# Norm scalings behind residual additions, four banks for the down projection, the last token tile in halves

**Profiler page.** One profiled execution on the slowest core, in us unless ns is written; L12 is line 12 of the kernel. 1 busy time (PEld: TensorE's weight loads), 2 busy tenths in 40 slices (PEclk: granted clock), 3 DMA queues, 4 the chain that ended last, 5 costly groups with the idle time before them and its releaser, 6 DMA issues.

```text
span 1879.6 us, 25437 instructions; the slowest of 8 cores (1850.9 to 1879.6 us)
## 1 busy us (share of the span) xinstructions
PE 1709.8 (91%) x8318; PEld 770.3 (41%) x8484; DVE 765.1 (41%) x1228; ACT 639.6 (34%) x1056; POOL 160.0 (9%) x307
## 2 busy tenths in 40 slices
PE   5999999999888898889989987799989999999986
PEld 1444444443334444434434433243334444444432
DVE  3324124223546676544644546344332331332244
ACT  6210110113335676565574555312331001101132
POOL 2000010100013334100000000000000000010000
PEclk9999999999989999999999998788889999999998
DMA  9320343511230001221221222621005132232012
GB/s 239 51 46 14 60 70 65 79 23 46 90 73 12 7 2 24 40 40 32 37 34 29 51 40 35 196 42 26 1 8 82 29 51 34 35 52 39 12 59 121
DMA packets 27776, 95.16 MB, mean 51 GB/s; under 512 B 3200, under 2 KB 3328, under 8 KB 24832
## 3 DMA queue, kind: packets, MB, share of 16 engines
q0 software_dynamic: 23472, 65.19, 20.8%
q1 hardware_dynamic: 4176, 28.34, 4.2%
HBM read 133.52 MB, written 16.78 MB: 80 GB/s over the span
## 4 chain that ended last, share of the span: by engine, by line
PE 78%; ACT 7%; DVE 6%; issue 5%; DMA 2%; POOL 1%; DVEq 0%; ACTq 0%; POOLq 0%
PE bank L321 77%; ACT s_fin L327 2%; ACT L327 1%; DVE s_xnT L333 1%; DVE s_hT L333 1%; DVE s_yatt L330 1%; DMA s_wm<-wmB 1%; PE bank L324 1%; ACT s_lnv L327 1%; DMA s_hT<-xT 1%; ACT s_T L327 1%; DMA s_watt<-watt 1%; ACT s_sq L327 1%; DVE s_acc L330 1%; DVE s_tmp L330 0%
## 5 line engine op out<-in xcount | busy, mean ns | idle before, releaser
L321 PE MATMUL bank<-s_xnT,s_wgu 128*128 128x512 bf16 x2761 | 620.9, 383 | 9.4 <-DVE s_xnT L333 5.3
L321 PEld LDWEIGHTS bank<-s_xnT,s_wgu 128*128 128x128 bf16 x2816 | 277.1, 99 | 348.4 <-issue 31.9
L321 PE MATMUL bank<-s_actT,s_wd 128*128 128x512 bf16 x1379 | 322.0, 387 | 18.9 <-DVE s_hT L333 17.1
L327 ACT ACTIVATE s_sg<-bank 128x512 f32<-128x512 f32 x176 | 105.1, 597 | 654.7 <-PE bank L321 639.4
L330 DVE TENSOR_TENSOR s_actT<-s_sg,bank 128x512 bf16<-128x512 f32 x176 | 120.9, 688 | 467.1 <-PE bank L321 446.7
L321 PE MATMUL bank<-s_xnT,s_watt 128*128 128x512 bf16 x1113 | 279.2, 385 | 17.9 <-ACT s_kR L327 5.2
L333 DVE SCALAR_TENSOR_TENSOR s_hT<-bank,s_hT 128x512 f32<-128x512 f32 x224 | 154.0, 691 | 235.5 <-PE bank L321 231.1
L321 PEld LDWEIGHTS bank<-s_actT,s_wd 128*128 128x128 bf16 x1408 | 139.2, 99 | 184.8 <-issue 31.5
L321 PEld LDWEIGHTS bank<-s_xnT,s_watt 128*128 128x128 bf16 x1152 | 104.8, 98 | 140.9 <-issue 36.9
L321 PE MATMUL bank<-s_xnT,s_wm 128*128 128x512 bf16 x500 | 138.2, 413 | 22.6 <-ACT s_sA L327 16.0
L327 ACT ACTIVATE s_sq<-s_hT 128x512 bf16<-128x512 f32 x128 | 78.8, 626 | 194.0 <-DVE s_hT L333 176.4
(11 more groups left out here) (85 smaller groups left out, 1161.4 us busy)
## 6 DMA issues: line engine op xcount, KB each, us to landing
s_wgu<-wgu POOLq DMA_DIRECT2D x44, 512.0 KB, 5.1
s_wd<-wd POOLq DMA_DIRECT2D x44, 256.0 KB, 8.7
s_watt<-watt POOLq DMA_DIRECT2D x36, 256.0 KB, 3.8
hsp<-s_hT SPq DMA_DIRECT2D x4, 2048.0 KB, 7.0
s_hT<-hsp SPq DMA_DIRECT2D x4, 2048.0 KB, 18.6
outT<-s_hT SPq DMA_DIRECT2D x8, 1024.0 KB, 4.0
s_hT<-xT POOLq DMA_DIRECT2D x6, 1024.0 KB, 24.4
s_whg<-whg POOLq DMA_DIRECT2D x8, 512.0 KB, 17.8
```

The source lines that it names most:

```text
L321: P.op("pe", lambda h: h.matmul(out, lhsT=lhsT, rhs=rhs, start=start, stop=stop, skip_group_check=skip), reads, writes, mm_ns(n))
L327: P.op("act", lambda h: h.activation(out=out, in_=in_, func=func, **kw), reads, writes, act_ns(n))
```

**Timings so far.**

| | us |
|---|---|
| time, median of 3 (lowest) | 1865.03 (1861.93) |
| profiled execution: its time, span of its slowest core | 1881.11, 1879.6 |
| spans of the eight cores | 1850.9 to 1879.6 |
| PE busy | 1709.8 (91%) |
| DVE busy, ACT busy | 765.1 (41%), 639.6 (34%) |
| residual additions, `s_hT<-bank,s_hT`, x224 | 154.0 (691 ns each) |
| scalings, `s_xnT<-s_hT,s_vecs,bank`, x96 | 64.3 (743 ns each) |
| squares, `s_sq<-s_hT`, x128 | 78.8 (626 ns each) |

**Computes.**

```python
def _rmsnorm(x, gain):
    xf = x.astype(jnp.float32)
    xf = xf * lax.rsqrt(jnp.mean(xf * xf, axis=-1, keepdims=True) + EPS)
    return xf.astype(x.dtype) * gain

def _swiglu(x, w_gate_up, w_down):            # D_FF = 2816
    a, b = jnp.split(x @ w_gate_up, 2, axis=-1)
    return (jax.nn.silu(a) * b) @ w_down

...
    h = h + 0.5 * _swiglu(_rmsnorm(h, ffn1_norm[l]), ffn1_w_gate_up[l], ffn1_w_down[l])
    h = h + _mixer(_rmsnorm(h, mix_norm[l]), ...)   # HGRN2 + dilated attention + w_out
    h = h + 0.5 * _swiglu(_rmsnorm(h, ffn2_norm[l]), ffn2_w_gate_up[l], ffn2_w_down[l])
  return _rmsnorm(h, final_norm)
```

**Patch.** Three edits. (1) In the norms behind the first feed-forward block, the output projection and the second block, each scaling of the first three tiles gets 900 ns added to its key in the scheduler, so that a residual addition that is modelled to be ready soon after is committed ahead of it. (2) `down` of the last part takes banks 4, 5, 2 and 3 in turn in place of 4 and 5; the parts before keep two. (3) In the second feed-forward block the last token tile is done as two halves of 256 columns: down projection, addition, norm and store; an output store of a half takes rows of 256 elements. All modelled durations follow the width.

```diff
                     if self.chunk:
                         s.chunk = self.chunk
+                        s.extra, self.extra = self.extra, 0.0
...
-                key = self.start_of(s.chunk) + s.bias
+                key = self.start_of(s.chunk) + s.bias + s.extra
...
         def norm_stream(tag, gcol, inplace, after):
-            for tt in range(4):
+            for tt, lo, hi in ((0, 0, 512), (1, 0, 512), (2, 0, 512)) + (((3, 0, 256), (3, 256, 512)) if inplace else ((3, 0, 512),)):
+                n_ = hi - lo
                 for c in range(8):
...
-                    STT(o_, h_[:, tt, c, :], vecs[:, gcol + c:gcol + c + 1], banks[6][:], ALU.mult, ALU.mult,
-                        [hT_t[c][tt], bt[6], vecs_t], [ot], 745.0)
+                    STT(o_, h_[:, tt, c, lo:hi], vecs[:, gcol + c:gcol + c + 1], banks[6][:, 0:n_], ALU.mult, ALU.mult,
+                        [hT_t[c][tt], bt[6], vecs_t], [ot], 55.0 + n_ * 1.3)
+                    P.extra = 900.0 if tag != "0" and tt < 3 else 0.0
                     yield None
                     if inplace and c % 4 == 3:
-                        after(tt, c // 4)
+                        after(tt, c // 4, lo, hi)
...
-        def store(tt, q):
+        def store(tt, q, lo, hi):
...
-            def down(grp, m, tt):
+            def down(grp, m, tt, dbs, lo=0, hi=512):
                 n = len(grp)
-                db = 4 + cnt["d"] % 2
+                db = dbs[cnt["d"] % len(dbs)]
...
-                            yield from down(grp, m, tt)
+                            yield from down(grp, m, tt, (4, 5))
...
-                    for tt in range(4):
+                    for tt, lo, hi in ((0, 0, 512), (1, 0, 512), (2, 0, 512)) + (((3, 0, 256), (3, 256, 512)) if which else ((3, 0, 512),)):
                         for m in range(8):
-                            yield from down(grp, m, tt)
-                            P.events.add("h%s_%d_%d" % (htag, m, tt))
+                            yield from down(grp, m, tt, (4, 5, 2, 3), lo, hi)
+                            P.events.add("h%s_%d_%d_%d" % (htag, m, tt, lo))
```

More of the change, by code:

```diff
@@ L64, in __init__ @@
         self.done = False
+        self.extra = 0.0
 class Prog:
@@ L393, in load_x @@
                 for c in range(8):
-                    P.events.add("h0_%d_%d" % (c, tt))
+                    P.events.add("h0_%d_%d_0" % (c, tt))
         def norm_stream(tag, gcol, inplace, after):
-            for tt in range(4):
+            for tt, lo, hi in ((0, 0, 512), (1, 0, 512), (2, 0, 512)) + (((3, 0, 256), (3, 256, 512)) if inplace else ((3, 0, 512),)):
+                n_ = hi - lo
                 for c in range(8):
-                    yield "h%s_%d_%d" % (tag, c, tt)
+                    yield "h%s_%d_%d_%d" % (tag, c, tt, lo)
@@ L400, in norm_stream @@
                     h_ = box["hT"]
-                    ACT(sq[c % 2][:], h_[:, tt, c, :], AF.Square, [hT_t[c][tt]], [sq_t[c % 2]])
+                    ACT(sq[c % 2][:, 0:n_], h_[:, tt, c, lo:hi], AF.Square, [hT_t[c][tt]], [sq_t[c % 2]], n_)
                     yield None
-                    MM(banks[7][:], ones_bf[:], sq[c % 2][:], c == 0, c == 7, [sq_t[c % 2], ones_t], [bt[7]])
+                    MM(banks[7][:, 0:n_], ones_bf[:], sq[c % 2][:, 0:n_], c == 0, c == 7, [sq_t[c % 2], ones_t], [bt[7]], n_)
@@ L404, in norm_stream @@
                     yield None
-                ACT(lnv[:], banks[7][:], AF.Ln, [bt[7]], [lnv_t], scale=1.0 / D, bias=EPS)
+                ACT(lnv[:, 0:n_], banks[7][:, 0:n_], AF.Ln, [bt[7]], [lnv_t], n_, scale=1.0 / D, bias=EPS)
                 yield None
-                ACT(banks[6][:], lnv[:], AF.Exp, [lnv_t], [bt[6]], scale=-0.5)
+                ACT(banks[6][:, 0:n_], lnv[:, 0:n_], AF.Exp, [lnv_t], [bt[6]], n_, scale=-0.5)
                 yield None
                 for c in range(8):
-                    o_, ot = (h_[:, tt, c, :], hT_t[c][tt]) if inplace else (xnT[:, c, tsl(tt)], xn_t[c][tt])
-                    STT(o_, h_[:, tt, c, :], vecs[:, gcol + c:gcol + c + 1], banks[6][:], ALU.mult, ALU.mult,
-                        [hT_t[c][tt], bt[6], vecs_t], [ot], 745.0)
+                    o_, ot = (h_[:, tt, c, lo:hi], hT_t[c][tt]) if inplace else (xnT[:, c, tsl(tt)], xn_t[c][tt])
+                    STT(o_, h_[:, tt, c, lo:hi], vecs[:, gcol + c:gcol + c + 1], banks[6][:, 0:n_], ALU.mult, ALU.mult,
+                        [hT_t[c][tt], bt[6], vecs_t], [ot], 55.0 + n_ * 1.3)
+                    P.extra = 900.0 if tag != "0" and tt < 3 else 0.0
@@ L425, in spill @@
                 reads=[hT_t[c][tt] for c in range(8)], writes=[hsp_t[tt]])
-        out_ds = [P.dsem() for _ in range(8)]
-        def store(tt, q):
-            DMA("sp", outT_d[tt, :, q * 2048:(q + 1) * 2048], box["hT"][:, tt, q * 4:(q + 1) * 4, :].rearrange("p c t -> p (c t)"),
-                out_ds[tt * 2 + q], 1048576, reads=[hT_t[c][tt] for c in range(q * 4, (q + 1) * 4)])
+        out_ds = [P.dsem() for _ in range(10)]
+        def store(tt, q, lo, hi):
+            DMA("sp", outT_d[tt, :, q * 2048:(q + 1) * 2048].rearrange("p (c t) -> p c t", c=4)[:, :, lo:hi],
+                box["hT"][:, tt, q * 4:(q + 1) * 4, lo:hi],
+                out_ds[tt * 2 + q + (2 if lo else 0)], 2048 * (hi - lo), reads=[hT_t[c][tt] for c in range(q * 4, (q + 1) * 4)])
         ffn_box = {}
@@ L478, in gate_up @@
                 yield None
-            def down(grp, m, tt):
+            def down(grp, m, tt, dbs, lo=0, hi=512):
                 n = len(grp)
-                db = 4 + cnt["d"] % 2
+                db = dbs[cnt["d"] % len(dbs)]
                 cnt["d"] += 1
                 for jj in range(n):
-                    MM(banks[db][:], wd_sb[:, jj, m * 128:(m + 1) * 128], actT[:, jj, tsl(tt)], jj == 0, jj == n - 1,
-                       [wd_t[jj], act_t[jj][tt]], [bt[db]])
+                    MM(banks[db][:, 0:hi - lo], wd_sb[:, jj, m * 128:(m + 1) * 128], actT[:, jj, tt * 512 + lo:tt * 512 + hi], jj == 0, jj == n - 1,
+                       [wd_t[jj], act_t[jj][tt]], [bt[db]], hi - lo)
                 yield None
                 h_ = box["hT"]
-                STT(h_[:, tt, m, :], banks[db][:], 0.5, h_[:, tt, m, :], ALU.mult, ALU.add,
-                    [bt[db], hT_t[m][tt]], [hT_t[m][tt]], 690.0)
+                STT(h_[:, tt, m, lo:hi], banks[db][:, 0:hi - lo], 0.5, h_[:, tt, m, lo:hi], ALU.mult, ALU.add,
+                    [bt[db], hT_t[m][tt]], [hT_t[m][tt]], 30.0 + (hi - lo) * 1.29)
                 yield None
@@ L1068, in wout @@
                     yield None
-                    P.events.add("h2_%d_%d" % (m, tt))
+                    P.events.add("h2_%d_%d_0" % (m, tt))
             P.events.add("w_done")
```

**Outcome.** The edit saved 2.6% of the run time.

The changed kernel takes 1816.15 us (median; 1814.49 the lowest) against 1864.91 us before, measured in turn: a ratio of 0.974, 95% interval 0.972 to 0.976.

A forecast was written before the change was run, and what follows sets the result against it. TensorE was taken to set the time, the change acting on its idle time in three tails: 14 us, 9 us and 5 us sum to 28 us, 1865 to 1837 us, in 8 of 10 cases between 1820 and 1853.

The forecast's parts named there:

- all three stretches: Gains forecast for the second block, 14 us, the first block's tail, 9 us, and behind the output projection, 5 us.
- the drain at the end: After TensorE's last matmul of the second block's down projection, 13 us: taken as no shorter than before.
- The stretch behind the output projection: TensorE waits 3.67 us there for a normed tile and a burst holds the additions: 5 us to gain.
- The lag that I counted as a cost: Second block: delayed scalings put the norm behind, two tiles of it partly left when TensorE has ended.
- First block: Its tail has the 3.42 us stall twice and the mixer's projections wait for the norms: 9 us to gain.
- Second block: Three stalls at tile boundaries, about 4.8 us each, should go; drain no shorter: 14 us in all.
- The rest of the room: At the tile boundaries, the delay lets one scaling go between two additions; four banks give the remaining room.
- The way to the other side: Norm lag grows by tile, mixer and gate projections wait, two tiles drain, some 20 us: about 1875 us; slower by over 2%: 0.03.

**Why the prediction was wrong.**

**The main cause.** The gain comes from the delay of the norm scalings alone. In the kernel before, eight scalings run as one burst of 5.36 us, and the residual additions wait behind them; with the delay an addition runs between two scalings, so banks come free and squares are ready in time. With only the delay the kernel took 1811.5 us, against 1865.5 before and 1816.2 with all three edits; with the delay and four banks 1810.6; with four banks alone 1859.0. The direction was right; the size, 28 us forecast and 48.8 measured, was not: all three stretches were priced too low, and the drain at the end, taken as unchanged, grew by 11.2 us.

**The stretch behind the output projection was mis-sized: 5 us forecast, 23 measured.** This is the step that failed most. I priced it from one row, the last wait of 3.67 us for a normed tile, and a little for additions held up by a burst. The list of TensorE's waits over the whole stretch of the kernel before, on a core with an undisturbed clock (waits for squares, then for normed tiles: total, times, longest), says more:

```profile
PE bank L321 <- ACT s_sq L327: 8.4, 7, 1.8
PE bank L321 <- DVE s_xnT L333: 6.2, 10, 3.7
```

That is 14.6 us, and the changed kernel has 0.2 us left there:

```profile
PE bank L324 <- DVE s_actT L333: 0.2, 1, 0.2
```

In this stretch the additions did not stop TensorE through the banks, as I had it. They stopped it through its own queue. A timeline of the kernel before, core 5, VectorE and then TensorE:

```profile
1295.75 5.35 DVE L333 SCALAR_TENSOR_TENSOR s_xnT<-s_hT,s_vecs,bank 128x512 bf16<-128x512 f32 x8 [2.13 <-ACT bank L327]
1301.03 1.28 DVE L333 SCALAR_TENSOR_TENSOR s_hT<-bank,s_hT 128x512 f32<-128x512 f32 x2
```

```profile
1299.94 0.38 PE L321 MATMUL bank<-s_xnT,s_wgu 128*128 128x512 bf16 x1 [0.28 <-DVE s_xnT L333]
...
1385.10 0.38 PE L321 MATMUL bank<-s_sq,s_ones_bf 128*128 128x512 bf16 x1 [1.78 <-ACT s_sq L327]
1389.14 70.38 PE L321 MATMUL bank<-s_xnT,s_wgu 128*128 128x512 bf16 x304 [3.67 <-DVE s_xnT L333]
```

The additions come only when the eight scalings are through (1301.03); gate matmuls wait chunk by chunk inside the burst, ones matmuls wait for squares of late additions, and at the end 1.78 and 3.67 us stand nearly side by side. Behind these two the clock is down. Windows of the same core before and behind them (the third number from the end is the granted clock):

```profile
1380.00:1389.00 9.00, 3.69 (x16) 1.33 (x14) 2.42 (x5) 3.75 (x5) 3.71 (x7) 0.87 0.37 64
1389.14:1399.14 10.00, 9.48 (x25) 2.84 (x26) 5.15 (x8) 1.88 (x2) 0.53 (x1) 0.61 0.68 125
1399.14:1410.00 10.86, 10.86 (x52) 4.96 (x51) 2.06 (x3) 2.13 (x4) 1.06 (x2) 1.00 0.87 145
```

After 9 us in which TensorE was busy for 3.69, the next 10 us were granted 0.61 on average, so part of them ran at the lower level, 1.2 GHz. The Trainium skill, "TensorE: Matmul & The Clock Gate", Part 1, says that idleness closes the gate and activity opens it again; this trace agrees (0.61 behind the idle stretch, 1.00 in the 11 us after that). With the same 2145 matmuls recorded, TensorE was busy for 472.35 us before and 464.29 after: 8.1 us more, beside 15 us of waits. By an estimate from the windows about 4 us of these are the lower clock (10 us at 0.61 in place of 1.00). The rest is not apportioned; a matmul that stands alone beside a wait counts 0.38 us in these timelines (1299.94, 1385.10), while 40 in an unbroken run count 8.79 us together, 0.22 each. With the delay taken away behind the output projection alone the kernel took 1839.0 us, 23 more than with it, and waits of 8.4 and 6.2 us were back: shown.

The lag that I counted as a cost may have helped here: with the norm behind, fewer gate matmuls are used up during the output projection and 40 of them run while the last tile is normed, where the kernel before had none. That is read from the two timelines and was not tried apart.

**First block: 9 us forecast, 14.1 measured.** The two stalls of 3.42 us were counted, the waits for squares (5.1 us of TensorE's waits there on core 5, 3.8 after) and the lower clock behind the stalls (busy time 78.0 to 72.8 us) only in part. The projections of the mixer (the part between the two feed-forward blocks) then began 14 us earlier, and the mixer kept its length of 744.5 us, so all of it reached the end.

**Second block: three stalls, 14 us forecast; the down projection lost 22.1 us, the drain behind its last matmul took 11.2 back.** TensorE's waits in this down projection before, core 5:

```profile
PE bank L321 <- DVE s_hT L333: 10.3, 3, 3.4
PE bank L321 <- ACT s_sq L327: 4.0, 5, 1.6
```

I counted the three stalls (10.3 us) and some 4 us of slower matmuls behind them. I left out the 4.0 us of waits for squares, and the matmuls lost more: TensorE's busy time fell from 69.4 to 59.5 us as the granted clock rose from 0.92 to 1.00. After the change 0.5 us of waits are left.

That the norm falls behind was right: the drain went from 13.5 to 24.7 us. I assumed that the halves would make up for it. They cost: with the last tile whole the drain is 20.95 us and the down projection 60.55 instead of 60.02, so the halves lose 3.2 us by these two traces. The chain has become one of late norms, not of a late last addition. VectorE at the end on core 5, first with the halves (the last two halved additions, then scalings), then with the last tile whole:

```profile
1785.90 0.42 DVE L336 SCALAR_TENSOR_TENSOR s_hT<-bank,s_hT 128x256 f32<-128x256 f32 x1 [0.45 <-PE bank L324]
1786.77 0.42 DVE L336 SCALAR_TENSOR_TENSOR s_hT<-bank,s_hT 128x256 f32<-128x256 f32 x1 [0.45 <-PE bank L324]
1787.11 4.03 DVE L336 SCALAR_TENSOR_TENSOR s_hT<-s_hT,s_vecs,bank 128x512 f32<-128x512 f32 x6
1792.61 5.36 DVE L336 SCALAR_TENSOR_TENSOR s_hT<-s_hT,s_vecs,bank 128x512 f32<-128x512 f32 x8 [1.47 <-ACT bank L330]
```

```profile
1788.55 5.35 DVE L336 SCALAR_TENSOR_TENSOR s_hT<-s_hT,s_vecs,bank 128x512 f32<-128x512 f32 x8 [2.74 <-ACT bank L330]
```

With the halves six scalings of the second tile are still to do when the down projection ends (1786.60), and the third tile's begin 6.0 us behind that end; with the last tile whole the second tile is done and the third's begin 3.7 us behind it (1784.85). That is 2.3 of the 3.75 us of longer drain. The halved additions come every 0.87 us, less than the 900 ns by which a scaling is put off, and none of the six scalings was committed between them; that this is why is read from the trace and the code and was not tried apart. The other 1.4 us come after the start of the third tile's scalings: a second sum, Ln, Exp and eight scalings of 3.22 us for 256 columns (I had estimated 2.9), where 512 columns take 5.36. The medians say the same (1816.2 with halves, 1810.6 without), but these two were not measured side by side, and their intervals against before overlap, so only the longer drain counts as shown. The net forecast of 14 against 10.9 measured came out close by luck: two errors partly cancelled.

**The rest of the room was not needed.** I let four banks share in removing the stalls. With the delay, four banks and two are 0.9 us apart; without it, four banks gain 6.5 us of 1865.5 by the medians (12 by the ratio of 0.993), and the wait of 3.42 us for a free bank becomes one of 2.42 us for a square. The Trainium skill, "Perfetto Trace Analysis", Optimization Strategy, says that a gap which repeats on the engine that should be saturated can mean too little PSUM for the next tile. Here the gap repeated at each boundary and TensorE waited for a bank, but these measurements say that the order on VectorE was at fault.

**The way to the other side,** norms that lag until mixer and gate projections wait and two tiles drain at the end, came by half: the drain of 24.7 us holds two tiles of norm and more, but TensorE waits only 0.2 us behind the output projection, so the kernel did not end slower.

**What to carry to other kernels.**

Where work that frees or feeds TensorE queues behind a burst of work that nobody needs yet, let the burst yield: here one scaling per addition was worth 54 us of 1865.5, while more banks behind the unchanged burst were worth 6.5 by the medians. Price a tail from the full list of TensorE's waits over the whole stretch and from its busy time at the same count of matmuls, not from the one longest row; here the longest wait was a sixth of the price. Before the last tile is cut in two, look at what the end really waits for: when late passes of the norm set it, two narrow passes are longer than a wide one. A fixed delay has to be weighed against the spacing of the work that it lets pass: with additions every 0.87 us a delay of 900 ns let no scaling in between.

**What was not expected of the hardware.**

A scaling over 256 columns costs more than half of one over 512: eight took 3.22 us against 5.36. Short waits of TensorE cost more than their own length: at the end of the output projection 1.78 and 3.67 us of waits were followed by 10 us at a mean granted clock of 0.61, and over the whole stretch 14.6 us of waits went with 8.1 us more busy time for the same number of matmuls.
